# Layer 0 attention with turned outputs: values stationary, probabilities moving, and score halves in turn

## The edit

The values become the stationary operand: for each block of keys, two products, one per key/value head, each with 64 value columns stationary and the turned probabilities of four heads (512 columns) moving; they write partitions 0 to 63 and 64 to 127 of one PSUM bank. The outputs thus come out turned, a head's 64 dimensions on partitions and the queries along the free axis. The reciprocal of the row sums is taken on a copy spread over 512 columns, four products with the identity turn it into PSUM bank 7, ScalarE copies it to SBUF, and VectorE multiplies. Score products of the two halves (partitions 0 to 63 and 64 to 127) alternate. In layer 0's `block_layer`, the groups of the right half of `A` aren't transposed any more, and the rows of the output weights are reordered on the host.

```diff
@@ block_ab_mixer
-        rden = sb("rden", [P, 2, B_HEADS])
+        rden = sb("rden", [P, 2, COLS])
+        rden_T = sb("rden_T", [P, COLS])
+        by_query = lambda x, r: x.rearrange("p (g q) -> p g q", q=P)[:, :, 0:r]
+        PAIRS = [(0, 1), (4, 5), (2, 3), (6, 7)]
+        HEADS = [h for pair in PAIRS for h in pair]
@@ scalar
+            def rden_copy(t):
+                r = rows(t)
+                act.wait_ge(rden_spread, t + 1)
+                if t >= 1:
+                    act.wait_ge(o_read, t)
+                act.copy(by_query(rden_T, r), by_query(banks[7], r)).then_inc(rden_copied, 1)
...
                 p_copy(t)
                 if t + 2 < NT:
                     q_copy(t + 2)
+                rden_copy(t)
                 if t + 1 < NT:
                     softmax(t + 1)
@@ vector, outputs(t)
-                dve.reciprocal(rden[0:r, t % 2], den[0:r, t % 2]).then_inc(rden_made, 1)
-                dve.wait_ge(rden_made, t + 1)
+                wide = den[0:r, t % 2].rearrange("p (kv g) -> p g kv", kv=B_KV).unsqueeze(3).to_broadcast([r, 4, B_KV, HD])
+                dve.reciprocal(rden[0:r, t % 2].rearrange("p (g kv d) -> p g kv d", kv=B_KV, d=HD), wide).then_inc(rden_made, 1)
                 dve.wait_ge(o_done, t + 1)
-                dve.tensor_tensor(A[0:r, t, A_WIDTH:D].rearrange("p (h d) -> p h d", d=HD),
-                                  banks[6][0:r].rearrange("p (h d) -> p h d", d=HD),
-                                  rden[0:r, t % 2].unsqueeze(2).to_broadcast([r, B_HEADS, HD]), ALU.mult).then_inc(o_read, 1)
+                dve.wait_ge(rden_copied, t + 1)
+                dve.tensor_tensor(by_query(A[:, t, A_WIDTH:D], r), by_query(banks[6], r), by_query(rden_T, r),
+                                  ALU.mult).then_inc(o_read, 1)
@@ tensor, scores(t)
-                for half in range(2):
-                    for b in range(4):
+                for b in range(4):
+                    for half in range(2):
                         if t >= 1 and b % 2 == 0:
-                            pe.wait_ge(s_read, B_HEADS * (t - 1) + 4 * half + b + 2)
+                            pe.wait_ge(s_read, B_HEADS * (t - 1) + 2 * b + 2 * half + 2)
@@ tensor, values(t)
-                for h in range(B_HEADS):
-                    if h % 2 == 0:
-                        pe.wait_ge(pt_read, 4 * t + h // 2 + 1)
-                    kv = h // 4
-                    for b in range(nb):
-                        w = kwidth(t, b)
-                        mm = pe.matmul(banks[6][0:r, h * HD:(h + 1) * HD], pT[0:w, h, b, 0:r],
-                                       vb[0:w, first_slot(t) + b, kv * HD:(kv + 1) * HD], start=(b == 0), stop=(b == nb - 1))
+                pe.wait_ge(pt_read, 4 * t + 4)
+                for b in range(nb):
+                    w = kwidth(t, b)
+                    for kv in range(B_KV):
+                        mm = pe.matmul(by_query(banks[6][kv * HD:(kv + 1) * HD], r), vb[0:w, first_slot(t) + b, kv * HD:(kv + 1) * HD],
+                                       pT[0:w, 4 * kv:4 * kv + 4, b, 0:r], start=(b == 0), stop=(b == nb - 1))
                 mm.then_inc(o_done, 1)
+
+            def spread_rden(t):
+                r = rows(t)
+                pe.wait_ge(rden_made, t + 1)
+                pe.wait_ge(qt_read, min(t + 3, NT))
+                if t >= 1:
+                    pe.wait_ge(rden_copied, t)
+                for g in range(4):
+                    mm = pe.matmul(banks[7][:, g * P:g * P + r], rden[0:r, t % 2, g * P:(g + 1) * P], ident[0:r, 0:r],
+                                   start=True, stop=True)
+                mm.then_inc(rden_spread, 1)
...
                 values(t)
+                spread_rden(t)
@@ Turn and block_layer
+        src = self.A[:, t, h * COLS:(h + 1) * COLS] if self.turned_before(n) else self.bank_of(n)[:]
...
+                             turned_before=lambda n: layer == 0 and n % 2 == 1),
...
+                if turns[kind].turned_before(n):
+                    return
```

More of the change, by code:

```diff
@@ L583, in block_ab_mixer @@
         den_made, rden_made = sem("den_made"), sem("rden_made")
+        rden_spread, rden_copied = sem("rden_spread"), sem("rden_copied")
+        rden_T = sb("rden_T", [P, COLS])
+        by_query = lambda x, r: x.rearrange("p (g q) -> p g q", q=P)[:, :, 0:r]
         block = c(nc.Block())
         nkeys = lambda t: P if t == 0 else (2 * P if t < SAMPLE else P + DEC)
+        PAIRS = [(0, 1), (4, 5), (2, 3), (6, 7)]
+        HEADS = [h for pair in PAIRS for h in pair]
         first_slot = lambda t: max(t - 1, 0) if t < SAMPLE else CACHE
@@ L636, in softmax @@
                 r, nk = rows(t), nkeys(t)
-                for h in range(B_HEADS):
-                    act.wait_ge(s_read, B_HEADS * t + h + 1)
-                    if t >= 1 and h == 0:
+                for n, h in enumerate(HEADS):
+                    act.wait_ge(s_read, B_HEADS * t + n + 1)
+                    if t >= 1 and n == 0:
                         act.wait_ge(pt_done, 4 * t)
@@ L652, in p_copy @@
                     bank = banks[4 + n % 2][:].rearrange("p (h b q) -> p h b q", h=2, b=2)
+                    pair = slice(PAIRS[n][0], PAIRS[n][1] + 1)
                     if t == SAMPLE:
-                        act.copy(pT[:, 2 * n:2 * n + 2, 0, 0:r], bank[:, :, 0, 0:r])
-                        act.copy(pT[0:DEC, 2 * n:2 * n + 2, 1, 0:r], bank[0:DEC, :, 1, 0:r]).then_inc(pt_read, 1)
+                        act.copy(pT[:, pair, 0, 0:r], bank[:, :, 0, 0:r])
+                        act.copy(pT[0:DEC, pair, 1, 0:r], bank[0:DEC, :, 1, 0:r]).then_inc(pt_read, 1)
                     else:
                         nb = nblocks(t)
-                        act.copy(pT[:, 2 * n:2 * n + 2, 0:nb, 0:r], bank[:, :, 0:nb, 0:r]).then_inc(pt_read, 1)
+                        act.copy(pT[:, pair, 0:nb, 0:r], bank[:, :, 0:nb, 0:r]).then_inc(pt_read, 1)
+            def rden_copy(t):
[4 more added lines that the diff above has]
+                act.copy(by_query(rden_T, r), by_query(banks[7], r)).then_inc(rden_copied, 1)
             q_copy(0)
@@ L702, in scores @@
                     dve.wait_ge(e_done, B_HEADS * t)
-                for h in range(B_HEADS):
+                for n, h in enumerate(HEADS):
                     kv, g = divmod(h, 4)
-                    if h % 2 == 0:
-                        dve.wait_ge(s_done, 4 * t + h // 2 + 1)
+                    if n % 2 == 0:
+                        dve.wait_ge(s_done, 4 * t + n // 2 + 1)
                     src = banks[2 * kv + g // 2][0:r, (g % 2) * 2 * P:(g % 2) * 2 * P + nk]
@@ L762, in q_transpose @@
                     pe.wait_ge(qt_read, t)
+                if t >= 3:
+                    pe.wait_ge(rden_copied, t - 2)
                 for b in range(4):
@@ L792, in p_transpose @@
                             at = (2 * hh + b) * P
-                            mm = pe.transpose(banks[4 + n % 2][0:w, at:at + r], E[0:r, 2 * n + hh, b * P:b * P + w],
+                            mm = pe.transpose(banks[4 + n % 2][0:w, at:at + r], E[0:r, PAIRS[n][hh], b * P:b * P + w],
                                               ident[0:r, 0:r])
@@ L800, in values @@
                     pe.wait_ge(o_read, t)
-                for h in range(B_HEADS):
-                    if h % 2 == 0:
-                        pe.wait_ge(pt_read, 4 * t + h // 2 + 1)
-                    kv = h // 4
-                    for b in range(nb):
-                        w = kwidth(t, b)
-                        mm = pe.matmul(banks[6][0:r, h * HD:(h + 1) * HD], pT[0:w, h, b, 0:r],
-                                       vb[0:w, first_slot(t) + b, kv * HD:(kv + 1) * HD], start=(b == 0), stop=(b == nb - 1))
-                mm.then_inc(o_done, 1)
+                pe.wait_ge(pt_read, 4 * t + 4)
[4 more added lines that the diff above has]
+                                       pT[0:w, 4 * kv:4 * kv + 4, b, 0:r], start=(b == 0), stop=(b == nb - 1))
+                mm.then_inc(o_done, 1)
+            def spread_rden(t):
[8 more added lines that the diff above has]
+                mm.then_inc(rden_spread, 1)
             q_transpose(0)
@@ L820, in _, with __init__ @@
                 values(t)
+                spread_rden(t)
 class Turn:
-    def __init__(self, nc, c, tag, name, A, xt_hi, xt_lo, ident, bank_of):
+    def __init__(self, nc, c, tag, name, A, xt_hi, xt_lo, ident, bank_of, turned_before=lambda n: False):
+        self.turned_before = turned_before
         self.A, self.hi, self.lo, self.ident, self.bank_of = A, xt_hi, xt_lo, ident, bank_of
@@ L844, in bank @@
     def bank(self, n):
-        return self.bank_of(n)[:].rearrange("p (b q) -> p b q", q=P)[:, :, 0:rows(n // 2)]
+        t, h = divmod(n, 2)
+        src = self.A[:, t, h * COLS:(h + 1) * COLS] if self.turned_before(n) else self.bank_of(n)[:]
+        return src.rearrange("p (b q) -> p b q", q=P)[:, :, 0:rows(t)]
     def high(self, act, n):
-        act.wait_ge(self.turned, n + 1)
```

(10 more changed lines are left out.)

## The program it belongs to

```python
def sink_attention(q, k, v, mask, sinks):
    s = jnp.einsum('bcqhgd,bcnhd->bchgqn', q, k).astype(jnp.float32) * HEAD_DIM ** -0.5
    s = jnp.where(mask[None, :, None, None, None, :], s, -jnp.inf)
    sk = sinks.astype(jnp.float32)[None, None, :, :, None, None]
    m = jnp.maximum(s.max(-1, keepdims=True), sk)
    e = jnp.exp(s - m)
    p = e / (e.sum(-1, keepdims=True) + jnp.exp(sk - m))
    return jnp.einsum('bchgqn,bcnhd->bcqhgd', p.astype(v.dtype), v)

# ab_mixer: a_out is the gated part A
    y = jnp.concatenate([a_out, b_out], axis=-1) @ w_out
# trunk
    x = layer_norm(ALPHA * x + y, ln1_g[layer], ln1_b[layer])
    x = layer_norm(ALPHA * x + sq_relu_mlp(x, ff_w1[layer], ff_w2[layer]), ln2_g[layer], ln2_b[layer])
```

## Where the time went without the edit

| | |
|---|---|
| time, median of 3 runs | 2752.07 us (2748.77 to 2752.14) |
| span of the profiled execution (its own time is not on the page) | 2737.1 us |
| TensorE matmul busy | 2598.6 us, 95% |
| VectorE, ScalarE busy | 1440.8 us (53%), 990.7 us (36%) |
| mixer stage, score and value products of layer 0 | about 215 to 295 us of the span |
| stretch 251.30 to 260.69 us (one tile) | 9.39 us: TensorE busy 9.06, VectorE 4.47, ScalarE 6.74; granted clock 1.00 |
| stretch 310 to 320 us (output projection) | 10 us: TensorE busy 10.00; granted clock 1.00 |
| ScalarE copy of turned queries, PSUM to SBUF (128 x 512) | 0.59 us |
| values product of the last tile (64 queries), 289.5 to 294.9 us | 5.39 us; granted clock 0.50 from 292 us on |
| transposes of `Turn`, all layers | 180 instructions |

### One profiled run, no edit

The page is one execution under the profiler, slowest core; times in us unless marked ns, Lnnn a source line. Parts: engine busy times, 40 slices in busy tenths (PEclk is TensorE's granted clock), DMA queues, the critical chain, the costliest instruction groups (busy, mean ns, idle before and its releaser), DMA issues. The chain is left out here.

```text
span 2737.1 us, 36418 instructions
## 1 busy us (share of the span) xinstructions
PE 2598.6 (95%) x14188; PEld 2285.5 (83%) x14188; DVE 1440.8 (53%) x2748; ACT 990.7 (36%) x1890; POOL 180.6 (7%) x170
## 2 busy tenths in 40 slices
PE   7999999999999999979888998889999999999996
PEld 6777779998989899868667888778898989899985
DVE  2435364445344444565667789954545344444435
ACT  3206334222323222222668655652522313222231
POOL 0300030000000000110013000001200000000003
PEclk9999999999999999989988999999999999999998
DMA  4110311110101010121100000022200101010111
GB/s 135 50 30 13 110 41 62 55 38 31 61 31 61 31 61 31 50 92 31 55 28 1 1 1 1 9 80 73 68 31 31 61 31 61 31 61 31 39 38 66
DMA packets 81279, 124.25 MB, mean 45 GB/s; under 512 B 6224, under 2 KB 54736, under 8 KB 81168
## 3 DMA queue, kind: packets, MB, share of 16 engines
q1 hardware_dynamic: 81168, 122.74, 13.7%
HBM read 110.98 MB, written 11.75 MB: 45 GB/s over the span
## 5 line engine op out<-in xcount | busy, mean ns | idle before, releaser
L1219 PE MATMUL psum<-xt_hi,layer_w_hi 128*128 128x384 f32 (+1 forms) x1536 | 506.2, 330 | 3.2 <-DVE xt_lo L853 3.2
L1221 PE MATMUL psum<-xt_hi,layer_w_lo 128*128 128x384 f32 (+1 forms) x1536 | 505.7, 329 | 0.0
L1220 PE MATMUL psum<-xt_lo,layer_w_hi 128*128 128x384 f32 (+1 forms) x1536 | 505.6, 329 | 0.0
L1134 DVE TENSOR_TENSOR act<-psum,act 128x512 f32<-128x512 f32 x540 | 366.1, 689 | 233.7 <-PE psum L1257 230.8
L1255 PE MATMUL psum<-layer_w_hi,layer_h_split 128*128 128x512 f32 x1024 | 400.0, 391 | 2.8 <-DVE layer_h_split L1122 1.6
L1256 PE MATMUL psum<-layer_w_lo,layer_h_split 128*128 128x512 f32 x1024 | 399.3, 390 | 0.0
L1257 PE MATMUL psum<-layer_w_hi,layer_h_split 128*128 128x512 f32 x1024 | 399.1, 390 | 0.0
L1219 PEld LDWEIGHTS psum<-xt_hi,layer_w_hi 128*128 128x128 f32 x1536 | 288.9, 188 | 4.7 <-DVE xt_lo L853 3.5
L1220 PEld LDWEIGHTS psum<-xt_lo,layer_w_hi 128*128 128x128 f32 x1536 | 288.9, 188 | 1.4
L1221 PEld LDWEIGHTS psum<-xt_hi,layer_w_lo 128*128 128x128 f32 x1536 | 289.1, 188 | 0.0
L1122 DVE TENSOR_TENSOR layer_h_split<-layer_h_raw,layer_h_split 128x384 fp32r<-128x384 f32 (+1 forms) x192 | 98.3, 512 | 353.1 <-ACT layer_h_split L1035 353.1
(11 more groups left out here) (234 smaller groups left out, 4193.8 us busy)
## 6 DMA issues: line engine op xcount, KB each, us to landing
layer_w_raw<-in_ff_w SPq DMA_DIRECT2D x64, 1024.0 KB, 6.3
ab_in_w_raw<-in_ab_w_in SPq DMA_DIRECT2D x12, 512.0 KB, 4.2
c_in_w_raw<-in_c_w_in SPq DMA_DIRECT2D x12, 512.0 KB, 3.6
ab_in_xt_raw<-in_xT SPq DMA_DIRECT2D x8, 512.0 KB, 4.2
layer_resid<-in_x SPq DMA_DIRECT2D x16, 256.0 KB, 2.8
x_scratch<-act SPq DMA_DIRECT2D x8, 512.0 KB, 2.6
layer_resid<-x_scratch SPq DMA_DIRECT2D x16, 256.0 KB, 2.6
out_y_prompt<-act SPq DMA_DIRECT2D x8, 512.0 KB, 2.6
```

The lines of the kernel that those rows point to most:

```text
L1134: dve.tensor_tensor(acc, banks[4 + g % 4][0:r], acc, ALU.add).then_inc(y_read, 1)
L1219: pe.matmul(out, w1_hi[:, k, w], xt_hi[:, k, a:b], start=(k == 0), stop=False)
L1220: pe.matmul(out, w1_hi[:, k, w], xt_lo[:, k, a:b], start=False, stop=False)
L1221: mm = pe.matmul(out, w1_lo[:, k, w], xt_hi[:, k, a:b], start=False, stop=(k == KT - 1))
```

## A guess before measuring

TensorE nearly fills the 9.32 us tile; afterwards a 13.1 us ring sets the pace, 30 us more over eight tiles, less about 5 and some 3 us given back: 22 us more, 2774 us, range 2748 to 2788.

## Timing with the edit

The edit cost 1.2% of the run time.

The changed kernel takes 2779.48 us (median of four runs, 2775.24 to 2784.46) against 2752.11 us before (four runs, 2748.77 to 2761.15). The medians are 27 us apart. The ratio on record, with its 95% interval, is 1.0116 (1.0093 to 1.0138), which is 26 to 38 us of 2752: slower. The forecast was 2774 us.

The account below looks back on a forecast made before the run.

Parts of the forecast that it names:

- The bound moves from TensorE to a ring: Layer 0's attention: TensorE nearly fills the 9.32 us query tile; afterwards a longer chain through reciprocal, spread and copy paces it.
- The reciprocal is charged by the column: VectorE's reciprocal on 512 columns instead of 8: 5 ns a column, 2.6 us above a 0.69 us product, 3.2 us.
- way to no loss: Reciprocal at 0.69 us and column tiles overlapping: ring 10.5 us, about 10 us more against 8 or more back, 2753 us.
- The ring of 13.1 us: Layer 0's attention, softmax through scores, reciprocal, spread and copy to next softmax: 13.1 us a tile, 3.8 more than before.
- The clock: The granted clock may fall in the longer gaps, making the kernel slower still; no size given.
- Eight tiles at 3.8 us, 30 us in all: Layer 0's attention: the longer ring costs 3.8 us a tile, 30 us over eight tiles.
- About 8 us given back: 36 transposes of the layer dropped, 0.15 us each, about 5 us; some 3 us at the end of the stage.
- The column tiles must run at once for the values to get faster: TensorE's values product, 3.68 us a tile, gets shorter if two column tiles run together; otherwise the kernel is slower still.

## Review

### Why the prediction was right, and where its terms were off

The main cause of the loss is a ring, a chain of steps from one tile's softmax to the next, that the change closed: the reciprocal on 512 columns (3.35 us), four products that turn it (the spread, 1.16 us) and a copy to SBUF (0.58 us), which stands ahead of the next softmax on ScalarE's queue. A steady tile took 9.32 us before; the full tiles take 12.80 to 13.72 us after. ScalarE waits 45.7 us in front of that copy over eight tiles. With the reciprocal alone narrowed to 8 columns, and a copy to spread it, the last product of the output projection started 21.1 us earlier, with the copy alone moved behind the softmax 25.3 us, and with both 47.1 us, where the change had made it 34.6 us later. The last of these runs, at 2727.46 us, is 0.6% faster than the kernel before, which took 2745.82 us beside it. VectorE's work grew by 28.8 us, close to the loss, but the run that only moved the copy keeps all of that work.

*The bound moves from TensorE to a ring: right.* The forecast was that TensorE's shorter values product would not matter, since a longer ring would set the pace. It fell from 3.68 to 1.94 us and the scores from 2.96 to 2.00 us, and the tile still grew by 3.5 to 4.4 us, with TensorE waiting 2.4 to 2.6 us a tile for the reciprocal.

*The reciprocal is charged by the column: right, the size in part by luck.* From 0.04 us more than an addition on 8 columns the forecast made 3.2 us for 512; it took 3.35 us. Both durations are read to 0.01 us, so 0.03 or 0.05 us would have made it 2.6 or 3.9 us. The reciprocal after the change reads each of its 8 columns 64 times over and writes 512. From 8 to 512 columns that is (3.353 - 0.203) / 504, 6.25 ns a column, while a copy of 512 columns takes 0.43 us, 0.84 ns a column. The Trainium skill, in the section "First, the fixed hardware budget" of "VectorE: DVE Perf Modes", says that the reciprocal is an iterative divide with a repeat count of 8. That fits a reciprocal that costs 7.4 times the copy a column, and 4.9 times the 0.69 us of a product of the same width, but the page has no time for it and no run here shows the count. The forecast's way to no loss, a reciprocal at the 0.69 us of other 512-wide operations, is refuted.

*The ring of 13.1 us: right.* Its terms, in us, were 4.16 from softmax to scores, 3.64 to the reciprocal, 3.2, 1.2 for the spread, 0.59 for the copy and 0.3 for hand-overs. In a tile after the change they were 4.07, 3.64, 3.41 to the start of the spread, 1.19 to that of the copy and 0.49 to the next softmax: 12.80 us. Measured from reciprocal to reciprocal, the first four periods were 13.71 to 13.72 us, the next two 12.80 and the one after 12.26 us. The 0.92 us between the first four and the next two match the spread, which took 2.08 us at a granted clock of 0.50 (255.24 to 257.25 us) and 1.16 us at 1.00 (282.68 to 283.76 us):

```profile
255.24 2.08 PE L833 MATMUL psum<-ident,ab_mix_rden 128*128 128x128 f32 x8 [2.55 <-DVE ab_mix_rden L736]
```

The clock, which the forecast named as a way to be slower still, is a second, small part of the loss in the ring: four times 0.92 us, 3.7 us. In a run with idle products in TensorE's gap, a tile at the full granted clock still took 12.81 us. What the clock costs at the end of the stage stays open.

*Eight tiles at 3.8 us, 30 us in all: too small.* What was off is less the ring than the time it was compared with. The sum took every tile before as a steady one of 9.32 us, but the first two took 6.2 and 7.7 us. From the first reciprocal to the eighth it was 59.8 us before and 92.7 us after, 32.9 us more, and the last softmax comes 4.0 us later still: 36.9 us.

*About 8 us given back: too large.* The 36 transposes that fall away were put at 5 us, by their pace alone; with only these put back the projection took 2.8 us longer, and from before to after the change it got 2.5 us shorter. The end of the stage was put at 3 us, from its last values product of 5.39 us; that one did shrink to 2.17 us, but the spread, 1.97 us at a granted clock of 0.50, and its copy come behind it. From the last softmax to the first product of the projection it is 16.2 us before (284.7 to 300.9) and 15.8 us after (322.2 to 338.0): 0.4 us. The two wrong terms pull the same way: 36.9 us, and 0.6 us by which the first reciprocal came later, less 0.4 and 2.5 us, is the 34.6 us at the projection's last product, where 22 were forecast. The timed medians differ by 27.4 us, and the ratio allows 26 to 38 us, so the forecast of 22 lies below what was measured, for these two reasons.

*The column tiles must run at once for the values to get faster: not borne out, without harm.* The forecast made the shorter values product hang on two column tiles, the two halves of 64 stationary columns, running together. With the products of one half made before those of the other, eight passes took the same 1.94 us.

### What to carry to other kernels

Before work moves off the fullest engine, follow what the new form adds through the queues of the others: a copy placed ahead of the next tile's first step ties that step to everything the copy waits for. Put such a copy behind it, or on a queue that has no such step. Take reciprocals on the narrowest tile and broadcast the result afterwards; the fastest run here did it in the operand of the instruction that needed it wide.

### What the hardware showed that I had not expected

A pass of the values product, with a 64-column stationary operand and 512 columns of f32 moving, takes 0.24 us (1.94 us for eight), whether or not it alternates with the other column half. The gate products before the stage, 128 columns stationary and 512 moving, came every 0.98 us at full clock, two passes each (in the kernel before, VectorE reads them at 208.10, 209.05, 210.07, 211.02 and 212.04 us, with a granted clock of 1.00), so about 0.49 us a pass. In the same way the four products that turn the reciprocals took 1.16 us in eight passes with 128 stationary columns, and 1.07 us in sixteen passes with 64, where each column of 8 reciprocals was read 64 times as the stationary operand. No run here shows why. The scores, 64 rows and 128 columns stationary, did gain from alternating their halves in the kernel before, with no other part of the change but the order of heads that goes with it: 2.00 us instead of 2.96 for sixteen passes.
